# Three rotating buffers instead of four for the output projection's weights, and two half pieces of expert 0 loaded into the freed place

**Trace summary.** The page is one execution under the profiler, slowest core; times in us unless marked ns, Lnnn a source line. Parts: engine busy times, 40 slices in busy tenths (PEclk is TensorE's granted clock), DMA queues, the critical chain, the costliest instruction groups (busy, mean ns, idle before and its releaser), DMA issues.

```text
span 2088.5 us, 40195 instructions
## 1 busy us (share of the span) xinstructions
PE 1774.9 (85%) x16846; PEld 1276.9 (61%) x16847; DVE 895.7 (43%) x1453; ACT 684.5 (33%) x930; POOL 196.2 (9%) x169
## 2 busy tenths in 40 slices
PE   7999999999999999999977777777666776766699
PEld 6888888888788888887744333333333333433377
DVE  4666655566465454545343232232222222222274
ACT  4456666566653433333321010011000110011073
POOL 3532323333100000000000000000000000000000
PEclk9999999999999999999989899899889888889899
DMA  9755555544455555658779999999999999999962
GB/s 177 183 135 134 136 140 138 137 133 128 142 168 195 189 194 191 232 191 311 268 293 422 425 426 426 426 425 426 425 426 426 427 426 426 425 428 426 419 236 81
DMA packets 258922, 593.14 MB, mean 284 GB/s; under 512 B 31530, under 2 KB 171050, under 8 KB 225322
## 3 DMA queue, kind: packets, MB, share of 16 engines
q1 hardware_dynamic: 258858, 592.19, 76.1%
HBM read 590.07 MB, written 2.10 MB: 284 GB/s over the span
## 4 chain that ended last, share of the span: by engine, by line
PE 53%; DMA 37%; DVE 4%; SPq 2%; DVEq 2%; issue 1%; ACT 1%; ACTq 0%
DMA ring<-in_w_e_down 36%; PE bank L761 22%; PE bank L572 9%; PE bank L575 5%; PE bank L952 4%; PE bank L1015 4%; PE bank L925 1%; DVEq L1379 1%; SPq L307 1%; DVE wl L1411 1%; SPq L290 1%; ACT ring L1069 1%; DVE ring L1494 1%; PE bank L911 1%; PE bank L900 0%
## 5 line engine op out<-in xcount | busy, mean ns | idle before, releaser
L1069 ACT ACTIVATE wh<-ring 128x2048 fp32r<-128x2048 f32 x156 | 297.5, 1913 | 220.8 <-DMA ring<-in_w_in 109.1
L1627 DVE TENSOR_TENSOR wl<-ring,wh 128x2048 fp32r<-128x2048 f32 x86 | 197.0, 2292 | 211.4 <-ACT wh L1069 211.4
L1069 ACT ACTIVATE mo<-bank 64x128 f32<-64x128 f32 (+5 forms) x248 | 75.5, 307 | 639.4 <-PE bank L939 306.4
L572 PE MATMUL bank<-xhl,wh 128*128 128x512 f32 x1024 | 276.7, 410 | 1.5 <-ACT wh L1069 1.5
L925 PE MATMUL bank<-ring,mo 128*32 128x128 f32 x5120 | 180.7, 302 | 103.7 <-DMA ring<-in_w_e_up 80.5
L925 PEld LDWEIGHTS bank<-ring,mo 128*32 128x32 f32 x5120 | 157.5, 122 | 133.6 <-DMA ring<-in_w_e_up 97.2
L952 PE MATMUL bank<-ring,mo 128*32 128x512 f32 x1024 | 161.3, 759 | 84.4 <-DMA ring<-in_w_e_down 78.1
L572 PEld LDWEIGHTS bank<-xhl,wh 128*128 128x128 f32 x1024 | 184.0, 189 | 45.4 <-issue 8.7
L480 POOL TENSOR_TENSOR wl<-ring,wh 128x512 fp32r<-128x512 f32 x132 | 176.4, 1368 | 331.6 <-ACT wh L1069 331.6
L761 PE MATMUL bank<-wh,xhl 128*128 128x512 f32 x768 | 186.4, 393 | 0.4 <-DVE mo L1456 0.4
L761 PEld LDWEIGHTS bank<-wh,xhl 128*128 128x128 f32 x768 | 143.4, 188 | 30.9 <-issue 0.8
(11 more groups left out here) (361 smaller groups left out, 2185.5 us busy)
## 6 DMA issues: line engine op xcount, KB each, us to landing
ring<-in_w_e_down SPq DMA_DIRECT2D x64, 2048.0 KB, 26.3
ring<-in_w_in SPq DMA_DIRECT2D x116, 1024.0 KB, 5.5
ring<-in_w_e_up SPq DMA_DIRECT2D x48, 2048.0 KB, 26.4
ring<-in_w_e_gate SPq DMA_DIRECT2D x32, 2048.0 KB, 30.8
up_odd<-in_w_e_up SPq DMA_DIRECT2D x16, 2048.0 KB, 39.3
xnT<-in_w_e_gate SPq DMA_DIRECT2D x16, 2048.0 KB, 30.7
mo<-in_w_e_gate SPq DMA_DIRECT2D x16, 2048.0 KB, 35.1
ring<-in_w_out SPq DMA_DIRECT2D x16, 1024.0 KB, 5.1
```

The costliest lines, as they stand in the source:

```text
L572: m = mm(to[:].rearrange("p (a n) -> p a n", a=2), wh[p][:, i, :], xhl[:, :, i, :], start=(i == 0), stop=False, skip_group_check=True)
L1069: return act.activation(out, in_, func, **kw)
L1627: tt(ul[u % PAIRS], unit_slot[u % PAIRS], uh[u % PAIRS], ALU.subtract).then_inc(sem("u_lo"), 1)
```

**Starting point.**

- median of 3 runs: 2089.26 us (2087.84 to 2091.32)
- profiled execution, its own time: 2090.63 us
- its span: 2088.5 us
- mean granted TensorE clock: 0.943
- PE busy: 1774.9 us (85%)
- DVE / ACT busy: 895.7 us (43%) / 684.5 us (33%)
- chain that ended last, by engine: PE 53%, DMA 37%
- its largest entries: DMA of w_e_down 36%, PE L761 22%

**Computes.**

```python
merged = sigmoid(g_a) * (out_a @ w_branch_a) + sigmoid(g_b) * (out_b @ w_branch_b) + sigmoid(g_c) * (out_c @ w_branch_c)
x = x + merged @ w_out                       # 2048 x 2048
h = rms_norm(x, ffn_norm)
group_logits, exp_logits = h @ w_group + b_group, h @ w_router + b_router
# each expert: (silu(xb @ w_gate[e]) * (xb @ w_up[e])) @ w_down[e], 2048 x 512 and 512 x 2048
x = x + sum of the two chosen experts, weighted
x = x + sigmoid(rms_norm(x, ple_norm) @ w_ple_gate) * (p @ w_ple_proj)
```

**Patch.** For units 72 to 87 the places become: unit 72 keeps place 0, and units 73 to 87 go round places 1, 2 and 3, so that a unit's load waits for unit u - 3. Place 0 (the raw half in m_flat[0], the high half in m_flat[2]) takes the first 1 MB half of expert 0's first up piece and of its first gate piece during the projection, at u = 76 and 77, as soon as unit 72 is done. After unit 85 only the other 1 MB halves of these two pieces are loaded. TensorE waits for both early halves before expert 0.

```diff
+RING3 = NG_U + 1
+def unit_place(u):
+    return u % PAIRS if u < RING3 else 1 + (u - RING3) % 3
+def unit_loads(u):
+    return sum(unit_place(i) == unit_place(u) for i in range(u + 1))
+def unit_ahead(u):
+    return max(i for i in range(u) if unit_place(i) == unit_place(u))
...
+        base.update(half_in=("x_in0", 16), x3T_in=("xnT_in", 8))
...
                 else:
-                    sp.wait_ge(*event("unit_mm", u - PAIRS + 1))
+                    sp.wait_ge(*event("unit_mm", unit_ahead(u) + 1))
...
-                sp.dma_start(unit_slot[u % PAIRS], of).then_inc(sem(f"ufull{u % PAIRS}"), 16)
+                sp.dma_start(unit_slot[unit_place(u)], of).then_inc(sem(f"ufull{unit_place(u)}"), 16)
...
-                if isinstance(e, int) and e == 0 and i < 2:
-                    return sp.dma_start(m_flat[i], weu_v[:, ds(e, 1), i * 4096:i * 4096 + 4096])
                 if isinstance(e, int) and e == 0 and i < 4:
-                    return sp.dma_start(m_flat[i], weg_v[:, ds(e, 1), (i - 2) * 4096:(i - 2) * 4096 + 4096])
+                    of, n = (weu_v if i < 2 else weg_v)[:, ds(e, 1), i % 2 * 4096:i % 2 * 4096 + 4096], 0 if i % 2 else 2048
+                    return sp.dma_start(m_flat[i][:, :, n:4096], of[:, :, n:4096])
...
+                if u in (76, 77):
+                    i = 2 * (77 - u)
+                    sp.wait_ge(*event("unit_mm", RING3))
+                    sp.dma_start(m_flat[i][:, :, 0:2048], (weu_v if i < 2 else weg_v)[:, 0:1, 0:2048]).then_inc(sem("half_in"), 16)
...
             def unit(u, to, hi, lo, k0, first, last, a=0, b=24, hold=None):
-                p = u % PAIRS
+                p = unit_place(u)
...
             pe.wait_ge(*event("wpp_in", 16))
+            pe.wait_ge(*event("half_in", 32))
             expert(0, 0)
...
             def unit_hi(u):
-                act.wait_ge(*event(f"ufull{u % PAIRS}", 16 * (u // PAIRS + 1)))
-                f(uh[u % PAIRS], unit_slot[u % PAIRS], ACT.Copy).then_inc(sem("u_hi"), 1)
+                act.wait_ge(*event(f"ufull{unit_place(u)}", 16 * unit_loads(u)))
+                f(uh[unit_place(u)], unit_slot[unit_place(u)], ACT.Copy).then_inc(sem("u_hi"), 1)
...
             def unit_lo(u):
                 dve.wait_ge(*event("u_hi", u + 1))
-                tt(ul[u % PAIRS], unit_slot[u % PAIRS], uh[u % PAIRS], ALU.subtract).then_inc(sem("u_lo"), 1)
+                p = unit_place(u)
+                tt(ul[p], unit_slot[p], uh[p], ALU.subtract).then_inc(sem("u_lo"), 1)
```

More of the change, by code:

```diff
@@ L100, in hybrid_trunk @@
                           "jobs"))) for i, name in enumerate(names)}
-        base.update(x3T_in=("xnT_in", 8))
+        base.update(half_in=("x_in0", 16), x3T_in=("xnT_in", 8))
         for b in range(PAIRS):
```

**After the run.** The edit cost 0.66% of the run time.

With the change the kernel takes 2100.95 us in the median (2099.49 to 2105.56, 4 runs) against 2088.55 us (2086.58 to 2091.32, 4 runs) before: 12.4 us slower. The ratio on record, taken over the runs, is 1.0066 with a 95% interval of 1.0054 to 1.0078; the two medians alone give 1.0059. The forecast started from 2089.26 us, the median of the first three of the runs before.

The account below looks back on a forecast made before the run. TensorE was taken to set the pace, almost without a gap. From 2089.26 us, 8.6 for two stalls and 1.2 for clock and additions to x gave 2099.1 us, between 2094 and 2105.

Parts of the forecast that it names:

- The stalls: TensorE before the router's partial logits: two waits of 4.3 us for late evacuations, at units 80 and 84, 8.6 us.
- The order: VectorE's program: the evacuation stands behind unit 80's low part, ending at 992.73 us where TensorE wants it at 988.43.
- The third evacuation: Third column group of the output projection: its evacuation has one more unit of room and should just make it.
- The clock: TensorE after a stall: a lower granted clock may show; 1.2 us allowed, together with the tight additions to x.
- The additions: Additions to x before the transposes: become tight; they share the estimated 1.2 us with the clock.
- The gain that wasn't there: Before expert 0: loading 2 MB of its weights earlier gains nothing, DMA engines already idle from 1066 to 1072 us.
- The other side: Loads return sooner, or slack between router and experts absorbs the delay: 2089.5 us; within 0.2% was given 0.11.

**Why the prediction was right.**

**The cause.** The kernel is 12.4 us slower because VectorE, which works in program order, evacuates the output projection's transposes only after it has made the low part of a later unit's weights (a unit is a 512x512 block; the low part is the weights less their rounded copy), and the ring of three delivers that unit's weights one unit later. TensorE then waits for the evacuation in front of the router's partial logits, 4.28 us at the first column group and 4.38 us at the second. With the evacuation moved ahead of those low parts, and the rest of the change kept, the kernel took 2088.71 us, ratio 1.0 (0.999 to 1.0009) against the kernel before. With the ring of three alone, and no weights of expert 0 loaded early, it took 2100.42 us. With four places and the evacuation moved one unit later it took 2107.21 us. So the order together with the delivery makes the cost, not the number of places as such.

**The stalls.** The forecast took the spans of one chain from the trace before: load released to copy 5.28 us, copy to low part 1.95, low part to evacuation 2.21, evacuation 1.28, together 10.72 us from the end of unit 77. The trace after shows 10.72 us. Two stalls of 4.3 us, 8.6 us, were forecast and 8.66 us measured. What made this exact is that neither the transfer nor the copies changed their length: only the release that starts the chain moved.

**The order.** In the kernel with the change VectorE did not start the evacuation, whose transposes ended at about 982.4 us, until 990.85, when the low part of unit 80 had been issued and was nearly done. "TensorE: Matmul & The Clock Gate" of the Trainium skill, in its section on the array's architectural detail, says that the queues of ScalarE and VectorE are strictly first in, first out; the trace agrees.

**The third evacuation.** The evacuation of the third column group was forecast to be just in time, and ran from 1048.51 to 1049.79 us, before its use at 1050.94.

**The clock, the term that was mis-sized.** For the lower clock behind the stalls and for waits on the additions to x together the forecast allowed 1.2 us. The additions cost nothing, but had almost no room left: the one for the first group ended at 981.22 us and the transposes began at 981.41, without a wait, where before the addition ended at 976.37 and the transposes began at 982.01. The clock cost 2.65 + 2.13 = 4.8 us, since the partial logits' matmuls took 3.63 us where they took 1.92 before and the next eight matmuls were slow as well. So 8.6 + 1.2 should have been 8.66 + 4.8 = 13.4 us in the profiled execution, the slowest of four. The difference of the medians, 12.4 us, is a little smaller; in the profiled execution of the ring of three without early halves the clock's part was 3.6 us, so this part varies between executions. The forecast named the danger, from the clock of 0.50 around the router, but gave no working for its size: it added 9.8 us in all where 12.4 were measured. That the total still came out within 2 us, 2100.95 for 2099.1, owes 0.7 us to chance, since the forecast started from 2089.26 us and the four runs before had a median of 2088.55.

**The gain that wasn't there.** That 2 MB loaded earlier save nothing was right. Before, the DMA engines stood idle (share 0.00) from 1066 to 1072 us, between the last loads that had a place and the first place that expert 0 freed; after, from 1076 to 1086 us. The early halves did not even lengthen that idle stretch: the last loads ahead of it are issued when the projection's last unit ends (from 1045.62 us before), and the change left them there. With the change in the better order they are issued from 1045.59 us, and the share is 0.20 from 1061 to 1066 us (0.22 before) and 0.00 from 1066 to 1071. The next transfer is issued when expert 0's matmuls release a place, at 1073.10 us before and 1073.68 us with the change in the better order. The kernels with the evacuation moved ahead take 2088.71 us with three places and the early halves, and 2088.92 with four places and without them.

**The other side** was that slack between router and experts, or faster loads, absorb the delay. Neither did: the last transposes of the projection start 13.0 us later and the first gate matmuls of expert 0 13.9 us later (1071.09 and 1085.00 us). The 0.9 us between the two arise in the router, in this pair of executions.

**What to carry to other kernels.**

When a buffer is taken from a ring, don't ask only whether the consumer of the weights still gets them in time: list every instruction that stands behind the later copy in an in-order engine's program, and see who waits for those. Here the matmuls had room to spare, and the small evacuation behind the copy had 1.15 us (it ended at 987.28 us and was wanted at 988.43). Before moving bytes forward, look for an idle stretch of the DMA engines between the old place of the load and its use: here there was one (share 0.00 from 1066 to 1072 us), and the earlier load gained nothing.

**What the runs showed of the hardware.**

A wait of 4.2 to 4.5 us in the middle of otherwise dense matmuls cost 1.6 to 2.7 us more behind it (four cases in two traces): in the kernel with the change the granted clock was 1.00 before the wait, averaged 0.88 over 988 to 992 us, stood at 0.50 from 992 to 996 and came back within 996 to 1000. In the cheapest case, 1.6 us, the clock was still 1.00 through the wait and fell only after the matmuls had begun again at 992.51 us. A wait of 6.5 to 6.6 us, with four places and the evacuation one unit later, cost 2.3 to 2.5 us behind it, no more than the shorter one. "TensorE: Matmul & The Clock Gate" of the Trainium skill, under its part on HAM oscillation, tells of the same fall after waits for data in a matmul kernel; the windows here agree, with a wait for VectorE in the place of one for a transfer.
